# Moving four of the 32 gate products of a mixer stage to the end of its block

### What is the reference?

```python
def hybrid_mixer(h, w_in, gate_b, ...):
    proj = h @ w_in
    y_a = short_conv_mixer(proj[..., SC_OFF:SB_OFF], sc_conv_w)
    q, k, v = jnp.split(proj[..., SB_OFF:RW_OFF], 3, axis=-1)
    y_b = stick_breaking_attention(...)
    y_c = rwkv7_mixer(proj[..., RW_OFF:SG_OFF], ...)
    y_d = spatial_gating(proj[..., SG_OFF:GATE_OFF], ...)
    gates = sigmoid(proj[..., GATE_OFF:] + gate_b)      # 4 x 1024 columns
    merged = (gates[:, :, 0] * (y_a @ sc_out) + gates[:, :, 1] * (y_b @ sb_out)
              + gates[:, :, 2] * (y_c @ rw_out) + gates[:, :, 3] * (y_d @ sg_out))
    return merged @ w_o
```

### What does the change do?

The places of the gate products in TensorE's list and of their readings in ScalarE's list change; their number stays 32. On TensorE one product fewer stands ahead of the low-rank matmuls (3 to 2), none behind them (2 to 0) and none ahead of the levels (1 to 0); after the last matmul of the group norm stand 6 instead of 2. ScalarE's readings follow, and a square root of a spare column ahead of the wait for `kk_sum` is dropped.

```diff
--- before.py
+++ after.py
@@ -687,7 +687,6 @@
                 sca.link(ins)
                 sca.link(a.activation(sb_l, sb_l, ACT.Exp, scale=-1.0))
                 sca.tell(a.activation(sb_l, sb_l, ACT.Ln, bias=ones[:, 0:1]), S("sb_logs"))
-                gate_reads(act, 1)
                 act.wait_ge(S("rw_mixed"), 1)
                 a.activation(z[0:64, 6, :], z[0:64, 6, :], ACT.Tanh)
                 sca.tell(a.activation(lora_h, g_z, ACT.Sigmoid), S("lora_in"))
@@ -697,8 +696,6 @@
                     a.activation(w_sig[:, c, :], b3(6)[:, c, :], ACT.Sigmoid, bias=col("rw_w0", c))
                     a.activation(a_sig[:, c, :], b3(7)[:, c, :], ACT.Sigmoid, bias=col("rw_a0", c))
                 sca.tell(a.activation(g_rw, b3(2), ACT.Copy), S("rw_sigmoids"))
-                gate_reads(act, 1)
-                a.activation(spare[:], ones[:, 0:1], ACT.Sqrt)
                 act.wait_ge(S("kk_sum"), 1)
                 sca.tell(a.activation(kk2, b3(3), ACT.Sqrt), S("kk_root"))
                 act.wait_ge(S("sg_var"), 1)
@@ -707,7 +704,7 @@
                 a.activation(decay, cum, ACT.Exp, scale=-DECAY_SCALE)
                 a.activation(d_inv, cum, ACT.Exp, scale=DECAY_SCALE)
                 sca.tell(a.activation(d_prev, d_prev, ACT.Exp, scale=-DECAY_SCALE), S("rw_decays"))
-                gate_reads(act, 4)
+                gate_reads(act, 3)
                 act.wait_ge(S("sb_arg"), 1)
                 sca.tell(a.activation(sb_k, sb_b, ACT.Exp), S("sb_exp"))
                 gate_reads(act, 3)
@@ -731,7 +728,7 @@
                 gate_reads(act, 5)
                 act.wait_ge(S("gn_inverse"), 1)
                 sca.tell(a.activation(yd2, yd2, ACT.Sqrt), S("gn_root"))
-                gate_reads(act, 2)
+                gate_reads(act, 6)
                 for b in range(2):
                     act.wait_ge(drained[b], ev_at.banks[b] + 1)
 
@@ -758,7 +755,7 @@
                     ins = mm(bank[5][:, hh * P:(hh + 1) * P], kk_z[p:p + 64, c, P:T], q_z[p:p + 64, c, P:T],
                              start=True, stop=True)
                 ins.then_inc(S("sb_scores"), 1)
-                gate_products(pe, 3)
+                gate_products(pe, 2)
                 pe.wait_ge(S("lora_in"), 1)
                 lw = f("lora")
                 for c in range(2):
@@ -767,7 +764,6 @@
                     mm(bank[7][:, o], lw[64:P, c * P:(c + 1) * P], z[64:P, 6, :], start=True, stop=True)
                     ins = mm(bank[2][:, o], lw[:, T + c * P:T + (c + 1) * P], lora_h, start=True, stop=True)
                 ins.then_inc(S("rw_lora"), 1)
-                gate_products(pe, 2)
 
                 pe.wait_ge(S("kk_squares"), 1)
                 pe.wait_ge(S("sb_keep"), 1)
@@ -828,7 +824,6 @@
                                      start=True, stop=True)
                         ins.then_inc(S("pair_done"), 1)
                         n += 1
-                gate_products(pe, 1)
                 for lev in range(1, LEVELS + 1):
                     pe.wait_ge(S("level_nt"), lev)
                     if lev == 1:
@@ -900,7 +895,7 @@
                 pe.wait_ge(S("gn_squares"), 1)
                 mm(bank[6][:, :], f("same"), yd2.rearrange("p c t -> p (c t)"), start=True, stop=True)\
                     .then_inc(S("gn_var"), 1)
-                gate_products(pe, 2)
+                gate_products(pe, 6)
 
 
         a5 = Area(arena, scratch_at)
```

### What did one profiled run look like?

How to read it: one execution, slowest core, us unless ns; L and a number is a source line. 1 busy time by engine, 2 the same in 40 slices (tenths; PEclk the granted TensorE clock), 3 DMA queues, 4 the chain that set the end, 5 groups by cost and what they waited for, 6 DMA issues and landing times. The chain is left out here.

```text
span 1775.4 us, 32794 instructions
## 1 busy us (share of the span) xinstructions
PE 1671.4 (94%) x11200; PEld 1517.3 (85%) x11200; DVE 1147.5 (65%) x2258; ACT 800.2 (45%) x1324; POOL 364.8 (21%) x228
## 2 busy tenths in 40 slices
PE   5999998779999989998899999999999999999997
PEld 4987897669999976777899999999999888888886
DVE  4454413747768773661539996677776577777776
ACT  3442112135554454213235655455555555555554
POOL 0030000404444000234736899000000000000000
PEclk9999998889999999999999999999999999999999
DMA  6513233225555522114443877555556766766663
GB/s 228 185 48 107 72 95 119 84 97 178 189 182 185 173 79 72 36 47 167 143 132 129 259 218 211 178 177 177 176 175 186 235 237 236 237 236 236 236 236 129
DMA packets 92804, 289.44 MB, mean 163 GB/s; under 512 B 10304, under 2 KB 27072, under 8 KB 92352
## 3 DMA queue, kind: packets, MB, share of 16 engines
q1 hardware_dynamic: 92304, 287.61, 49.7%
q10 hardware_dynamic: 432, 0.90, 0.1%
HBM read 270.64 MB, written 17.83 MB: 162 GB/s over the span
## 5 line engine op out<-in xcount | busy, mean ns | idle before, releaser
L259 PE MATMUL psum<-arena_parts 128*128 128x256 f32 (+2 forms) x1664 | 482.0, 290 | 42.6 <-DVE ring_parts L254 11.3
L261 PE MATMUL psum<-arena_parts,ring_parts 128*128 128x256 f32 (+1 forms) x1600 | 453.7, 284 | 0.0
L259 PEld LDWEIGHTS psum<-arena_parts 128*128 128x128 f32 x1664 | 319.0, 192 | 46.6 <-issue 22.6
L2544 DVE TENSOR_TENSOR ring_parts<-ring,arena_parts 128x512 fp32r<-128x512 f32 x418 | 282.8, 690 | 116.5 <-ACT arena_parts L2344 96.1
L261 PEld LDWEIGHTS psum<-arena_parts,ring_parts 128*128 128x128 f32 x1600 | 307.4, 192 | 0.0
L260 PE MATMUL psum<-h_parts,arena_parts 128*128 128x256 f32 x1024 | 287.2, 280 | 0.0
L254 POOL TENSOR_TENSOR ring_parts<-ring,arena_parts 128x1024 fp32r<-128x1024 f32 x87 | 228.1, 2638 | 284.0 <-ACT arena_parts L250 266.9
L230 PE MATMUL psum<-h,ring 128*128 128x256 f32 x896 | 213.8, 398 | 5.9 <-DVE arena L1365 5.9
L230 PEld LDWEIGHTS psum<-h,ring 128*128 128x128 f32 x896 | 176.8, 200 | 35.6 <-issue 9.3
L2313 PE MATMUL psum<-arena_parts,x_parts 128*128 128x512 f32 x512 | 201.8, 394 | 2.7 <-DVE x_parts L2571 2.7
L2314 PE MATMUL psum<-ring_parts,x_parts 128*128 128x512 f32 x512 | 201.0, 392 | 0.0
(11 more groups left out here) (528 smaller groups left out, 2952.5 us busy)
## 6 DMA issues: line engine op xcount, KB each, us to landing
ring<-stream SPq DMA_DIRECT2D x473, 512.0 KB, 3.5
kept<-arena SPq DMA_DIRECT2D x128, 128.0 KB, 2.2
arena<-kept SPq DMA_DIRECT2D x32, 512.0 KB, 4.4
arena<-first SPq DMA_DIRECT2D x1, 2144.0 KB, 8.1
arena<-second SPq DMA_DIRECT2D x1, 1632.0 KB, 6.4
x<-x_t SPq DMA_DIRECT2D x1, 1024.0 KB, 5.6
out<-arena SPq DMA_DIRECT2D x4, 256.0 KB, 2.1
arena<-last ACTq DMA_DIRECT2D x1, 512.0 KB, 3.4
```

What stands on the lines that cost most here:

```text
L259: nc.tensor.matmul(dst, stationary[0], moving[0], start=first, stop=False)
L261: return nc.tensor.matmul(dst, stationary[1], moving[0], start=False, stop=last_one)
L2544: v.tensor_tensor(low[:, s, w], ring[:, s, w], expert_high[:, m % 2, w].bitcast(F32), ALU.subtract)\
```

### How fast was the old version?

| | |
|---|---|
| median of 3 runs | 1777.14 us (1776.74 to 1779.09) |
| profiled execution, time | 1777.14 us |
| profiled execution, span | 1775.4 us |
| TensorE matmul busy | 1671.4 us, 94% of the span |
| VectorE busy | 1147.5 us, 65% |
| ScalarE busy | 800.2 us, 45% |
| this block in the trace | about 106 to 302 us from the span's start |

### Did it help?

Run time went up by 0.97%.

| | before | after |
|---|---|---|
| median | 1777.14 us (1770.97 to 1779.09, 5 runs) | 1793.68 us (1791.55 to 1796.36, 5 runs) |
| profiled execution, time | 1777.14 us | 1792.67 us |
| profiled execution, span | 1775.4 us | 1790.9 us |

The kernel became slower: ratio 1.0097, 95% interval 1.0074 to 1.0119, or 16.5 us between the medians. The forecast was 1791.3 us.

The account below looks back on a forecast made before the run. VectorE was taken to bound the early places, while the block's end waits for the added products to be read. 14.1 - 1.0 + 1.1 = +14.2 us, 1777.1 + 14.2 = 1791.3 us, range 1786 to 1797.

Parts of the forecast that it names:

- main term: End of the block: four more products with nothing beside them, 3.54 us each, +14.1 us.
- two small terms: -1.0 us for waits ended around the low-rank matmuls; +1.1 us for a lower granted clock behind new idle stretches.
- VectorE, not TensorE, set the pace where the products were taken out: First two places: VectorE is the bound, so three products return at most 2.06 us; ahead of the levels, nothing.
- The strongest way to no loss: Whole block: TensorE's queue paces it, 14.1 us leave early and return at the end, 1775 us; chance within 0.2% 0.05.
- the rival: Four products cut short in old places: if TensorE's queue paces the whole block, 12.4 us less, about 1765 us.
- 1.0 us to come back ahead of the levels: Around the low-rank matmuls: VectorE's waits of 0.78 and 1.28 us, at most 2.06 us, counted as 1.0 returned.
- the table load: ScalarE, wait for `kk_sum`: with the spare square root dropped, its table load is issued ahead of the wait, costing nothing.
- 1.1 us for a lower clock: Idle stretches before the key-norm matmul and the levels may lower the granted clock: half of one 2.15 us loss.

### Why was the prediction right?

It forecast 1791.3 us in a range of 1786 to 1797, and the measured median was 1793.68, 16.5 us over the 1777.14 of before where 14.2 had been summed. The direction and the main term were right; two small terms were mis-sized and one statement was wrong. The two small terms, -1.0 and +1.1 us, nearly cancelled in the sum; measured, they were -2.5 and +2.7 us in the first pair of traces and 0.0 and +2.5 in the second. That they cost the forecast so little was luck.

**Main cause: four products at the end of the block with nothing beside them.** The last product is read at 314.49 us, while VectorE's last operation of the block starts at 299.95; before, these were 301.10 and 299.36. From the group norm's last sum to the next block's first matmul it is 25.1 and 24.9 us in two traces after, against 12.3 and 10.8 before: +12.8 and +14.1 us of the 16.5. The prediction had +14.1, from 3.54 us a product; the readings follow each other every 3.45 us. With three of the four products moved the stretch took 22.4 us, with one moved 14.5. Two sides of this stay open. For one product, 14.5 us are 2.3 or 3.8 more than before, depending on the trace of before. And with the last four products cut to one of eight weight blocks at the end, the stretch fell by 9.5 us, but the kernel only from 1793.68 to 1789.63 us: the last short product waited 1.91 us for its weights, and the next block's first 30 matmuls took 9.22 us instead of 6.71, so the products there also hide weight loads.

**Right: VectorE, not TensorE, set the pace where the products were taken out.** The strongest way to no loss had been that TensorE's queue paces the whole block, so that 14.1 us leave early and return late. It falls: with the four products cut to one of eight weight blocks in their old places the kernel took 1782.33 us, 5.7 us more than before, where the rival wanted 12.4 us less. TensorE merely waited longer for the same VectorE results, 6.93 us ahead of the key norm's sum and 5.29 us ahead of the first level.

**Mis-sized: 1.0 us to come back ahead of the levels.** Wherever the early products were moved, that stretch took 84.9 to 85.1 us against 85.1, but for one execution with 82.6. The hole let the key norm's matmuls start right behind VectorE, 23.7 us into the block instead of 26.3. But they ran slowly (two matmuls in 2.05 us, 1.02 before); the granted clock from 131 to 138 us was 0.76 and 0.69 in two traces after, 1.00 before. So the three gate products behind them began, counted from the block's start, 1.0 us earlier in the first trace and no earlier in the second. VectorE's first wait shrank from 0.78 to 0.59 us in both; its second, 1.28 us before, was 0.46 in the first trace and 1.53 in the second. TensorE thus did pace this short stretch once it ran at the lower clock, and the lower clock took back what the hole had given.

**Wrong, at no visible price: the table load.** The prediction had the square root's table load issued ahead of the wait once the spare square root was gone. It came behind: 1.28 us starting at 133.47, after ScalarE had been idle for 6.97 us. VectorE still waited 0.59 us because of it and of the slow matmuls ahead of it. That the waits behind absorbed this is read from the trace; the spare was not put back alone. With the four products cut short in their old places, a kernel that keeps the spare, the load stood ahead of the wait (at 128.40 us) and VectorE did not wait there, but nothing of it was left at the levels. At the group norm the load did come ahead, at 282.80 us in the kernel before, 13.5 us before its square root. The Trainium skill, "ScalarE: Activation LUTs", section "What ACT_TABLE_LOAD costs", gives about 1283 ns for a load; the trace agrees, 1.28 us.

**Mis-sized: 1.1 us for a lower clock.** The five levels took 62.0 to 62.4 us in every kernel without the full product ahead of them, against 59.7, so 2.4 to 2.7 us more; in the kernel after all of it lies in the first level. TensorE's wait grew from 1.64 to 5.29 us (4.66 where a product cut to an eighth stood there), and behind it the granted clock of the kernel after was 0.83 over 190.5 to 206 us, a mixture of the two levels 1.2 and 2.4 GHz; with only the three early products moved, and this one left, it stayed at 1.00. The same 16 matmuls took 3.78 instead of 2.05 us, the product behind them 4.60 instead of 3.62. The Trainium skill, "TensorE: Matmul & The Clock Gate", Part 1, says that the slow level is the default and activity releases it; the rows agree. It also says that the number of slow matmuls varies from run to run for one kernel. The trace agrees here too: from 152 to 159 us one execution of the changed kernel was granted 1.00, another 0.76, which is worth 1.6 us; the two of the kernel before had 0.76.

**Not in the sum: the next block.** Its merge, which applies the gates, took 45.2 and 42.9 us after, 43.1 and 41.8 before. The lengths overlap, and two executions of the same kernel differ by 2.3 and 1.3 us, so whether any of it belongs to the change stays open. The spans of the two pairs of traces differ by 15.5 and 17.8 us: the end is 12.8 and 14.1 of it, the levels 2.7 and 2.5, the stretch ahead of them -2.5 and 0.0, the merge 2.1 and 1.1, all else 0.5 and 0.2, each rounded. The 5.7 us of the kernel with the four cut short in their old places are not explained in full either: its block was longer by 1.8 us than in the first trace of before, 3.3 than in the second; the remainder lies in the merge and behind it.

### What carries over to other kernels?

Work that fills an engine's waits cost little where it stood here and its full length where nothing stood beside it: before moving a filler, look at what the next step on that engine waited for with the filler still there, and at which engine ends last where it goes. A filler on TensorE may also be what keeps the granted clock up, so a hole that looks free (1.64 us of waiting turned into 5.29) was paid for behind it with 2.4 to 2.7 us. A stretch that one trace shows 2 us shorter should be seen in a second trace before it is believed: three stretches of these two blocks changed by 1.3 to 2.5 us between two executions of the same program. And times read from two traces are compared from the start of the block, which here lay 0.92 us apart.

### What did the runs show of the hardware?

In the merge VectorE's operations take longer while GpSimd subtracts beside them. Timeline of the kernel before: the cast of line 983, once with GpSimd idle and once beside its subtractions.

```profile
312.14 0.29 DVE L983 CAST arena_parts<-arena 128x256 fp32r<-128x256 f32 x1
...
312.95 0.69 DVE L971 TENSOR_TENSOR arena<-psum,arena 128x512 f32<-128x512 f32 x1
312.99 7.64 POOL L254 TENSOR_TENSOR ring_parts<-ring,arena_parts 128x1024 fp32r<-128x1024 f32 x3 [191.04 <-ACT arena_parts L250]
...
315.94 2.47 DVE L982 TENSOR_TENSOR arena<-arena 128x256 f32<-128x256 f32 x1
...
318.45 2.33 DVE L983 CAST arena_parts<-arena 128x256 fp32r<-128x256 f32 x1
```

The same cast takes 0.29 us and 2.33 us, the latter about as long as one of the three subtractions (7.64 / 3 = 2.55 us); the operation on PSUM at 312.95 keeps its 0.69 us. Eight operations of VectorE are stretched in each trace, but not the same ones, which fits a merge of 41.8 to 45.2 us in two executions each of the two kernels. That GpSimd is the cause is not shown: no run here separated the two engines. The other finding is that a load of ScalarE's table can come behind a semaphore's wait (133.47 us in the kernel after) or ahead of one (283.86 us) in the same block.
